# Layer norms and the output tiles ahead of them in two token halves

**Trace summary.** The page is one execution under the profiler, slowest core; times in us unless marked ns, Lnnn a source line. Parts: engine busy times, 40 slices in busy tenths (PEclk is TensorE's granted clock), DMA queues, the critical chain, the costliest instruction groups (busy, mean ns, idle before and its releaser), DMA issues.

```text
span 3694.2 us, 43500 instructions
## 1 busy us (share of the span) xinstructions
PE 3511.1 (95%) x16084; PEld 2841.4 (77%) x16084; DVE 1751.0 (47%) x2386; ACT 1280.4 (35%) x1810; POOL 1253.9 (34%) x526
## 2 busy tenths in 40 slices
PE   8999998899999999999899999989998999999898
PEld 7888776878886788877687888758787877877577
DVE  3322456563314533145666331573686387344733
ACT  3222344242224422233524222453343244444343
POOL 4444322044443344432203444333321322342122
PEclk9999999999999999999999999989999999999999
DMA  4222211022222222222102222212211211231111
GB/s 152 97 97 97 74 64 40 1 91 97 97 97 80 80 97 97 97 74 69 51 1 75 97 97 97 96 66 86 75 57 46 80 63 57 75 108 63 46 52 57
DMA packets 76650, 280.99 MB, mean 76 GB/s; under 512 B 8512, under 2 KB 8640, under 8 KB 76128
## 3 DMA queue, kind: packets, MB, share of 16 engines
q1 hardware_dynamic: 75600, 274.66, 22.4%
q10 hardware_dynamic: 912, 4.39, 0.3%
HBM read 276.92 MB, written 2.10 MB: 76 GB/s over the span
## 4 chain that ended last, share of the span: by engine, by line
PE 86%; DVE 9%; ACT 2%; issue 2%; DMA 0%; ACTq 0%; DVEq 0%; SPq 0%
PE ps L1407 15%; PE ps L1409 15%; PE ps L1408 15%; PE ps L1450 3%; PE ps L1451 3%; PE ps L1452 3%; PE ps L1863 2%; PE ps L1474 2%; PE ps L1476 2%; PE ps L1475 2%; PE ps L1849 2%; PE ps L1905 1%; PE ps L1789 1%; PE ps L1790 1%; PE ps L1791 1%
## 5 line engine op out<-in xcount | busy, mean ns | idle before, releaser
L428 POOL TENSOR_TENSOR w_lo<-raw,w_hi 128x1024 fp32r<-128x1024 f32 x514 | 1242.3, 2420 | 2416.7 <-ACT w_hi L478 2416.4
L1407 PE MATMUL ps<-x_hi,w_hi 128*128 128x512 f32 x2624 | 1074.4, 409 | 4.6 <-issue 4.6
L1409 PE MATMUL ps<-x_hi,w_lo 128*128 128x512 f32 x2624 | 1024.7, 391 | 0.0
L1408 PE MATMUL ps<-x_lo,w_hi 128*128 128x512 f32 x2624 | 1024.0, 390 | 0.0
L478 ACT ACTIVATE w_hi<-raw 128x1024 fp32r<-128x1024 f32 x514 | 541.5, 1056 | 1127.2 <-PE ps L1409 593.2
L1407 PEld LDWEIGHTS ps<-x_hi,w_hi 128*128 128x128 f32 x2624 | 494.7, 189 | 128.2 <-issue 29.3
L1408 PEld LDWEIGHTS ps<-x_lo,w_hi 128*128 128x128 f32 x2624 | 494.6, 188 | 121.4 <-issue 22.6
L1409 PEld LDWEIGHTS ps<-x_hi,w_lo 128*128 128x128 f32 x2624 | 493.5, 188 | 105.2
L941 DVE TENSOR_TENSOR T<-T,ps 128x512 f32<-128x512 f32 x88 | 60.5, 687 | 571.6 <-PE ps L1409 562.3
L946 DVE TENSOR_TENSOR h_lo<-T,h_hi 128x512 f32 x88 | 237.1, 2694 | 10.8
L535 ACT ACTIVATE T<-ps 128x512 f32<-128x512 f32 x88 | 52.7, 598 | 360.6 <-PE ps L1409 354.6
(11 more groups left out here) (302 smaller groups left out, 5056.5 us busy)
## 6 DMA issues: line engine op xcount, KB each, us to landing
raw<-in_weights SPq DMA_DIRECT2D x514, 512.0 KB, 3.3
Y<-in_x_t SPq DMA_DIRECT2D x1, 2048.0 KB, 7.9
mem<-in_mem_t ACTq DMA_DIRECT2D x2, 1024.0 KB, 6.4
out_t<-Y SPq DMA_DIRECT2D x8, 256.0 KB, 2.2
ple_p<-in_p_t ACTq DMA_DIRECT2D x2, 512.0 KB, 4.7
mat<-in_mats SPq DMA_DIRECT2D x1, 768.0 KB, 11.6
masks<-in_masks ACTq DMA_DIRECT2D x1, 576.0 KB, 8.4
rope<-in_rope_b ACTq DMA_DIRECT2D x1, 512.0 KB, 6.3
```

The lines of the kernel that those rows point to most:

```text
L428: pool.tensor_tensor(g.wl[:, k, :], g.raw[:, k, :], g.wh[:, k, :], ALU.subtract).then_inc(s.lo_ready, 1)
L1407: mm(out, wh[:, c], xh[:, kc, :], start=kc == 0, stop=False)
L1408: mm(out, wh[:, c], xl[:, kc, :], start=False, stop=False)
L1409: ins = mm(out, wl[:, c], xh[:, kc, :], start=False, stop=kc == DC - 1)
```

**Old kernel.**

| | us | share of the span |
|---|---|---|
| median of 3 runs | 3697.24 | |
| profiled execution, span | 3694.2 | 100% |
| TensorE busy | 3511.1 | 95% |
| VectorE busy | 1751.0 | 47% |
| ScalarE busy | 1280.4 | 35% |
| GpSimd busy | 1253.9 | 34% |
| the chain that ended last, on TensorE | | 86% |
| the same, on VectorE | | 9% |

**Task.**

```python
def layer_norm(x, g, b):
    mu = jnp.mean(xf, axis=-1, keepdims=True)
    var = jnp.mean(jnp.square(xf - mu), axis=-1, keepdims=True)
    return (xf - mu) * lax.rsqrt(var + LN_EPS) * g + b
...
for i in range(DEPTH):
    x = layer_norm(ALPHA * x + 0.5 * swiglu(x, ffn_w_in[i, 0], ffn_w_out[i, 0]), ln_g[i, 0], ln_b[i, 0])
    mix = token_mix(x, ...)
    x = layer_norm(ALPHA * x + mix, ln_g[i, 1], ln_b[i, 1])
    x = layer_norm(ALPHA * x + 0.5 * swiglu(x, ffn_w_in[i, 1], ffn_w_out[i, 1]), ln_g[i, 2], ln_b[i, 2])
    ple = jax.nn.sigmoid(x @ ple_w_gate[i] + ple_b_gate[i]) * (p[i] @ ple_w_proj[i])
    x = layer_norm(ALPHA * x + ple, ln_g[i, 3], ln_b[i, 3])
...
for i in range(DEPTH):
    h = rmsnorm(x, norm_g[i]); mem_h = rmsnorm(mem, mem_norm_g[i])
    # mixer, memory attention (keys and values from mem_h @ w_mem_kv), gate, output product
```

**Patch.** The last output tile before a feed-forward norm, and the last two before the other layer norms, are made in two halves of 256 tokens, each in its own PSUM bank. Sums, statistics and the norm itself run on the first half, then the second; writes, sums and variance of the second half stand inside the first half's loops (`late_part(1)`, `variance(1)`). `split_tiles` multiplies the first half for two tiles, then for the third, then the second half for all three, with the second half's statistics inside. Weight splits on ScalarE stand at fixed places of the norm. The gates of the late halves are made by Exp, Ln, Exp in place of Sigmoid. The separate mean (a copy from PSUM) is gone. After the eighth layer norm the RMS norm of the first block goes by halves too, with the memory's keys and values between its parts; `key` and `value` are those of the memory. The clock-keeping products at all these places are gone.

```diff
+HALF = S // 2
+HALVES = (slice(0, HALF), slice(HALF, S))
+LAST = DC - 1
+def late(n):
+    return (6, 7) if n % 2 else (7,)
+def early(n):
+    return DC - len(late(n))
...
+    def norm(n, eps, units, gates=None, middle=None):
         if n == 0:
             act.wait_ge(s.const_landed, 32)
-        if squared < DC:
-            log_exp_tables()
-        for j in range(squared, DC):
-            act.wait_ge(s.y_done, 8 * n + j + 1)
-            square(n, j, g.Y[:, j, :])
-        if n == 7:
-            hi(BASE["A"] + 4)
-        act.wait_ge(s.stat_done, 2 * n + 1)
-        fn(g.T[:, 0, :], ps[:, 0, :], ACT.Square, scale=1.0 / D).then_inc(s.mean_sq, 1)
-        act.wait_ge(s.var_done, n + 1)
-        inv_sqrt(g.T[:, 5, :], g.T[:, 6, :], 1.0, eps, s.std_done)
-        for j in range(DC):
-            act.wait_ge(s.norm_done, 8 * n + j + 1)
-            fn(g.Y[:, j, :], g.Y[:, j, :], ACT.Identity, scale=vec("ln_g", 8 * n + j),
-               bias=vec("ln_b", 8 * n + j)).then_inc(s.x_done, 1)
-            act.wait_ge(s.x_done, 8 * n + j + 1)
-            if n < 7:
-                fn(g.XH[:, j, :], g.Y[:, j, :], ACT.Copy).then_inc(s.xhi_done, 1)
-            else:
-                square(X_TURN[0], j, g.Y[:, j, :])
-                if j in (2, 4, 6):
-                    hi(BASE["A"] + 4 + j // 2)
+        units = list(units)
+        def next_unit():
+            if units:
+                hi(units.pop(0))
+        def late_part(half):
+            for j in late(n):
+                if gates is not None:
+                    gates(j, half)
+                if half == 0 and j == late(n)[0] and n % 4 == 3:
+                    square(n, 5)
+            for j in late(n):
+                square(n, j, half)
+        late_part(0)
+        mean_square(n, 0)
+        next_unit()
+        deviation(n, 0, eps)
+        for half in range(2):
+            cols = HALVES[half]
+            for j in range(DC):
+                act.wait_ge(s.norm_done, by_half(n, half, j))
+                fn(g.Y[:, j, cols], g.Y[:, j, cols], ACT.Identity, scale=vec("ln_g", 8 * n + j),
+                   bias=vec("ln_b", 8 * n + j)).then_inc(s.x_done, 1)
+                act.wait_ge(s.x_done, by_half(n, half, j))
+                if n < 7:
+                    fn(g.XH[:, j, cols], g.Y[:, j, cols], ACT.Copy).then_inc(s.xhi_done, 1)
+                else:
+                    x_square(0, half, j)
+                    if half and j in (2, 5):
+                        next_unit()
+                if half == 0:
+                    if j == 1:
+                        next_unit()
+                    if j == 3:
+                        late_part(1)
+                        next_unit()
+                    if j == 5:
+                        mean_square(n, 1)
+                    if j == 6:
+                        deviation(n, 1, eps)
+                    if j == 7:
+                        next_unit()
+                        if middle is not None:
+                            middle()
+        assert not units
+    def x_square(i, part, j):
+        if j >= 2:
+            act.wait_ge(s.rsum_done, SUMS * (2 * i + part) + j - 1)
+        cols = X_PARTS[i][part]
+        fn(g.T[:, 2 + j % 2, cols], g.Y[:, j, cols], ACT.Square).then_inc(s.rsq_done, 1)
...
+        def gate(j, half):
+            cols, out = HALVES[half], g.T[:, 4 + j % 2, HALVES[half]]
+            if half == 0:
+                act.wait_ge(s.late_mm, 2 * n + j - 5)
+                act.wait_ge(s.y_done, y_early(n, j - 2))
+            else:
+                act.wait_ge(s.unit_done, gate_unit(u0, j) + 1)
+            link(fn(out, ps[:, LATE_BANK[3][j, half], 0:HALF], ACT.Exp, scale=-1.0,
+                    bias=g.small[:, 12, 8 * l + j:8 * l + j + 1]))
+            link(fn(out, out, ACT.Ln, bias=one))
+            fn(out, out, ACT.Exp, scale=-1.0).then_inc(s.sig_done, 1)
...
+    def norm(n, write):
+        def late_part(half):
+            for j in late(n):
+                write(j, half)
+            for j in late(n)[:-1]:
+                sum_y(n, j, half)
+            if half == 0:
+                sum_sq(n, early(n) - 1)
+            for j in late(n)[:-1]:
+                sum_sq(n, j, half)
+        def banks(half):
+            return (ps[:, b, 0:HALF] for b in STAT_BANK[norm_kind(n)][half])
+        def variance(half):
+            total, squares = banks(half)
+            var = g.T[:, 6, HALVES[half]]
+            dve.wait_ge(s.stat_done, stat(n, half, 1))
+            dve.wait_ge(s.mean_sq, 2 * n + half + 1)
+            link(v.scalar_tensor_tensor(out=var, in0=squares, scalar=1.0 / D, in1=g.T[:, 0, HALVES[half]],
+                                        op0=ALU.mult, op1=ALU.subtract))
+            v.tensor_scalar(var, var, 0.0, None, ALU.max).then_inc(s.var_done, 1)
+        def centre(half, j):
+            if j < DC:
+                total, _ = banks(half)
+                y = g.Y[:, j, HALVES[half]]
+                link(v.scalar_tensor_tensor(out=y, in0=total, scalar=-1.0 / D, in1=y, op0=ALU.mult, op1=ALU.add))
+        def after(half, j):
             if n < 7:
-                low(n + 1, j)
+                low(n + 1, j, half)
             else:
-                sum_sq(X_TURN[0], j)
-        dve.wait_ge(s.stat_done, 2 * n + 2)
-        dve.wait_ge(s.mean_sq, n + 1)
-        link(v.scalar_tensor_tensor(out=var, in0=ps[:, 1, :], scalar=1.0 / D, in1=g.T[:, 0, :],
-                                    op0=ALU.mult, op1=ALU.subtract))
-        v.tensor_scalar(var, var, 0.0, None, ALU.max).then_inc(s.var_done, 1)
-        link(v.tensor_scalar(mean, ps[:, 0, :], 1.0 / D, None, ALU.mult))
-        def centre(j):
-            if j < DC:
-                link(v.tensor_tensor(g.Y[:, j, :], g.Y[:, j, :], mean, ALU.subtract))
-        centre(0)
-        dve.wait_ge(s.std_done, n + 1)
-        for j in range(DC):
-            v.tensor_tensor(g.Y[:, j, :], g.Y[:, j, :], g.T[:, 5, :], ALU.mult).then_inc(s.norm_done, 1)
-            if j >= 1:
-                after(j - 1)
-            centre(j + 1)
-        after(DC - 1)
+                x_sum(0, half, j)
+        late_part(0)
+        variance(0)
+        for half in range(2):
+            cols = HALVES[half]
+            centre(half, 0)
+            dve.wait_ge(s.std_done, 2 * n + half + 1)
+            for j in range(DC):
+                v.tensor_tensor(g.Y[:, j, cols], g.Y[:, j, cols], g.T[:, 5, cols], ALU.mult).then_inc(s.norm_done, 1)
+                if j >= 1:
+                    after(half, j - 1)
+                centre(half, j + 1)
+                if half == 0 and j == 3:
+                    late_part(1)
+                if half == 0 and j == 6:
+                    variance(1)
+            after(half, DC - 1)
...
+    def split_tiles(q, u0, outs):
+        def part(half, tiles, last):
+            cols = HALVES[half]
+            for kc in range(DC):
+                pe.wait_ge(s.xhi_done, x_split(q, half, kc))
+                c = slice(kc * P, (kc + 1) * P)
+                for t in tiles:
+                    wh, wl = weight(u0 + t)
+                    mm(outs[t][:, cols], wh[:, c], g.XH[:, kc, cols], start=kc == 0, stop=False)
+                    mm(outs[t][:, cols], wl[:, c], g.XH[:, kc, cols], start=False, stop=False)
+                pe.wait_ge(s.xlo_done, x_split(q, half, kc))
+                for t in tiles:
+                    wh, _ = weight(u0 + t)
+                    ins = mm(outs[t][:, cols], wh[:, c], g.XL[:, kc, cols], start=False, stop=kc == DC - 1)
+                    if last and kc == DC - 1:
+                        ins.then_inc(s.unit_done, 1)
+                if tiles == (0, 1) and kc == 2:
+                    stats(q - 1, 1)
+        pe.wait_ge(s.lo_ready, u0 + 2)
+        part(0, (0, 1), False)
+        pe.wait_ge(s.lo_ready, u0 + 3)
+        part(0, (2,), False)
+        part(1, (0, 1, 2), True)
...
+    def half_tile(out, u, half, ready):
+        wh, wl = weight(u)
+        cols = HALVES[half]
+        if half == 0:
+            pe.wait_ge(s.lo_ready, u + 1)
+        for kc in range(DC):
+            c = slice(kc * P, (kc + 1) * P)
+            mm(out, wh[:, c], g.XH[:, kc, cols], start=kc == 0, stop=False)
+            mm(out, wh[:, c], g.XL[:, kc, cols], start=False, stop=False)
+            ins = mm(out, wl[:, c], g.XH[:, kc, cols], start=False, stop=kc == DC - 1)
+        ins.then_inc(ready, 1)
...
+        for q in range(3 * FFC):
+            ins = block(q, ps[:, 4 + q // FFC, :], slice(0, S))
             if q % DC == DC - 1:
                 ins.then_inc(s.unit_done, 1)
-    def stats(n):
+        ins.then_inc(s.late_mm, 1)
+        for q in range(3 * FFC, 4 * FFC):
+            ins = block(q, ps[:, LATE_BANK[0][7, 0], 0:HALF], HALVES[0])
+        ins.then_inc(s.late_mm, 1)
+        pe.wait_ge(s.y_done, y_early(n, 3))
+        for q in range(3 * FFC, 4 * FFC):
+            ins = block(q, ps[:, LATE_BANK[0][7, 1], 0:HALF], HALVES[1])
+            if q % DC == DC - 1:
```

(245 more changed lines are left out.)

116 lines of the change are left out of this document (63 added, 53 removed).

**Predicted.** TensorE was taken to bound the kernel, waiting for the layer norm where the change acts. About 16 us from the norms and 13 us at the last layer norm sum to 29 us: 3668 us predicted, range 3638 to 3700 us.

**Effect.** The kernel needs nearly the same time, 0.32% more.

The changed kernel takes 3707.4 us (median of 5 runs, 3705.88 to 3711.31) against 3695.93 us before (median of 5 runs): ratio 1.0032, 95% interval 1.0020 to 1.0044. It is slower by some 11 us. The profiled executions are 3703.8 and 3694.2 us long, 9.6 us apart.

The account below looks back on a forecast made before the run.

Parts of the forecast that it names:

- The hole ahead of the first tiles: Before the next stage's first products: a TensorE hole of some 14 us at the first norm, mostly hidden by the lead.
- The half-width passes: VectorE's passes in the norms: fixed cost stays, 0.42 us each, so 48 of them take 20 us instead of 16.
- The second half's work and the weight splits inside the chain: In the norms: second half's writes, sums, variance, with splits queued on ScalarE, add some 5 to 6 us to the in-order chain.
- the forecast's two terms: In the norms: half-width passes taking 20 us instead of 16, and second-half work with splits adding 5 to 6 us.
- The last layer norm and the first RMS norm: There TensorE's 7.0 us idle and 12.8 us filler shrink through earlier squares and keys and values in holes: 13 us gained.
- The way to the other side: First tiles: gaps without filler halve the clock, each norm loses some 5 us, about 3710 us; chance of slower 0.14.

**Why the prediction was wrong: GpSimd's splits held VectorE inside the norms.**

**The main cause.** The change places two to six splits of weight units inside every norm: ScalarE makes a unit's high part, and GpSimd's subtraction for the low part then reads memory for 2.4 to 2.6 us. VectorE's passes with both inputs in SBUF do not get on meanwhile: in the seven norms that lead into the next stage's first tiles (the three output tiles multiplied chunk by chunk behind the norm), 18 of them grew from 0.42 to as much as 2.0 us, 25.7 us in all, on the chain that feeds TensorE. With GpSimd busy as long on these units, but mostly with fills that only write, the changed kernel took 3674.67 us, 32.7 us less than the changed kernel as it was (3707.4 us) and 21.4 us less than the kernel before (ratio 0.9944). In the profiled executions 25.4 us of the difference lie in the seven norms, nearly the excess of those passes, and the rest behind them. So the halving is faster where nothing reads beside it, and the placing of the splits turns that into a loss of 11 us. That run leaves out most of these units' low parts; a complete kernel with the splits moved out of the norms was not run.

In the old order no unit was split while VectorE normalised in those seven norms. But the sign stood elsewhere in the old trace: the passes that sum squares, both inputs in SBUF and made while units are split, and the scaling passes, two of which have a split under them in the eighth norm, have these lines (minimum, median, maximum in ns):

```profile
L890 DVE TENSOR_TENSOR T<-T x60: 684/693/2774, 329.3 to 3287.9; 128x512 f32<-128x512 f32 x60
```

```profile
L923 DVE TENSOR_TENSOR Y<-Y,T x64: 681/684/2773, 383.4 to 2469.4; 128x512 f32<-128x512 f32 x64
```

24 of the 60 passes over squares are long, each under a split, and the page gave their mean as 1403 ns, twice the 0.69 us on which the forecast rested. One of them stands in the very hole at the first norm that the forecast counted, and TensorE waits for it:

```profile
374.05 2.35 POOL L428 TENSOR_TENSOR w_lo<-raw,w_hi 128x1024 fp32r<-128x1024 f32 x1 [3.04 <-ACT w_hi L478]
...
374.59 2.35 DVE L890 TENSOR_TENSOR T<-T 128x512 f32<-128x512 f32 x1 [11.13 <-ACT T L496]
...
376.99 1.97 PE L1487 MATMUL ps<-T,mat 128*128 128x512 f32 x2 [3.32 <-DVE T L890]
```

A maximum or mean far off the shortest pass of a line asks what ran beside it.

The Trainium skill, page "SBUF — State Buffer", section "Who interferes with whom", states it: a VectorE instruction with two SBUF inputs contends with a GpSimd instruction that reads SBUF, not with one that only writes it, and one with at most one SBUF input, outside what the page calls the 2-port perf modes, does not. The traces agree: passes of 0.42 us took up to 2.03 us under a split in the seven norms and 0.42 to 0.43 us under the fills, and with one input in PSUM seven passes under a split in the kernel before stayed at 0.69 us. One input does not keep a pass clear in every case, though: of the ten copies within SBUF on this line of the kernel before, 6 are long, each under a split.

```profile
L888 DVE COPY T<-T x10: 426/2140/2144, 325.6 to 3279.5; 128x512 f32<-128x512 f32 x10
```

**The hole ahead of the first tiles** was forecast to be mostly hidden by a lead of 8 us (6 us for mixers and gates), the time that the second half of the last tile still multiplies. Right for the feed-forward norms: the first tiles begin 11.1 to 12.3 us earlier. Wrong for the mixers, 2.1 and 4.1 us: the hole of 14 us was read at the first norm alone, while before the mixers' norms the sums followed the last tile at once. Last product to first product is 9 us there (768.6 to 777.5 us), most of it sums and filler. Two late tiles bring little, and the mixers lose 3.0 us each even without the collisions.

**The half-width passes** were sized at 0.42 us from one row of 0.69 us; they take 0.42 us where nothing holds them.

**The second half's work and the weight splits inside the chain**, forecast at 5 to 6 us a norm, are the step that failed. It priced the splits as ScalarE's queue alone (they take 1.05 us each there) and left out that each has a GpSimd half. Forecast was a net gain of 3 to 4 us at each feed-forward norm and 1 to 2 us at each mixer norm; measured were gains of 0.2 to 3.1 us and losses of 4.7 and 6.8 us. The first tiles of the feed-forward norms became 9.2 to 11.0 us longer, near the 9 to 10 us that the forecast's two terms add up to, but that is luck: without the collisions they are only 5 us longer (21.4 against 16.4 us; 6 us at the fourth), and these norms gain 5.1 to 7.3 us each.

**The last layer norm and the first RMS norm** were to give 13 us and cost 6.7 us, the largest single miss of the sum. Between the fifth gate tile and the memory's second key norm the time went from 78.8 to 85.5 us; with GpSimd only writing it is 77.9 us. Even then the filler and idle time that were to go (19.8 us) come back as waits for VectorE and ScalarE, 16.3 us of them ahead of that key norm alone. The chain through those two engines sets the end there, not the products, and keys and values put into its holes shorten little. At the second RMS norm the change does win: from the end of the output product before it to the second key norm 35.0 us instead of 39.7 us.

**The total.** The 21.4 us that the kernel with the fills gains are not far from the forecast's 29 us, but its parts are not the forecast's: some 25 us at the feed-forward norms (12 to 16 us forecast), a loss of 6 us at the mixers (a gain of 2 to 4 us forecast), and 1 us at the last layer norm (13 us forecast).

**The way to the other side** named 3710 us by a halved clock. The time is near, the mechanism is not it. Half-rate stretches do grow, from 144 to 190 us over the kernel. But with ten products a norm that nobody reads, which brought the clock to 1.00 there and half-rate stretches to 170 us, the first tiles of the feed-forward norms still took 25.4 us and the kernel 3713.91 us. Taking the filler away from the old order cost 16 us, which the forecast had at nothing; in the new order without collisions the first tiles of those norms run at 1.00 without any. How much of the 32.7 us is due to the clock, which rose where the collisions went, was not separated over the whole kernel; at the first norm no share of it shows, as the first tiles ended at 401.57 us with the full clock and at 401.58 us without.

**What to carry to other kernels.**

Before work of one engine is moved into another's chain, ask what the engine behind it will do at that moment: here ScalarE's split was the visible cost, and GpSimd's reading behind it the larger one. Where VectorE is on the critical path, keep GpSimd's reading operations away; passes that took one operand from PSUM were not held here. A hole measured at one stage is not the hole at the others: measure it at each kind before multiplying.

**What the runs showed of the hardware.**

In the seven norms that lead into first tiles, a pass of VectorE with two SBUF inputs that began under a split (0.9 to 1.0 us after the split's start) ended 0.28 to 0.29 us after the split did, 18 times out of 18: it got through only at the split's end. It goes the other way too. The seven splits that began just after a VectorE pass with two SBUF inputs took 2.62 to 2.64 us and that pass kept its 0.42 to 0.43 us; the other eleven, seven of which began during a pass with one input in PSUM, took 2.37 to 2.41 us. Whichever began second waited.

GpSimd's fill of 128x960 took 0.90 to 0.93 us and disturbed no pass. ScalarE's passes in these norms were at most 0.02 us longer beside either. A run of 256-column products with waits of up to 1.3 us between them had a granted clock of 0.86 to 0.94; without those long waits the same stage had 1.00 in the feed-forward norms.
